# Weight sums in 22 half-width units, and two half tiles of the last norm turned inside the last pass

### Which function is being tuned?

```python
z = x @ w["w_in"]                 # gates, queries, keys, values of three branches
...                               # GLA, sliding window attention, memory attention, merge, w_o
x = layer_norm(ALPHA * x + mix, w["ln1_g"], w["ln1_b"])
f, conv_new = conv_ffn(x, conv_hist, w["w_up"], w["conv_w"], w["conv_b"], w["w_down"])
x = layer_norm(ALPHA * x + f, w["ln2_g"], w["ln2_b"])
```

### What does the change do?

The 11 steps of the weight sums become 22 units of half the columns (256 of 512 in each quarter), and `s_buf` becomes two halves used by turns. The load of unit n+1 is issued ahead of the sums of unit n, behind a wait for the stores of unit n-1, which had the same half; each half has its own pair of semaphores. Each unit still has two loads, four sums and four stores, each of half the bytes. At the end, the transposes of the complete halves of tiles 7 and 8 stand behind steps 7 and 9 of the last pass, and those of tile 6 behind step 5 in place of step 6.

```diff
-        def weight_sums(k):
-
-            a11, a21, a12, a22 = (s_buf[:, i // 2, 512 * (i % 2):512 * (i % 2) + 512] for i in range(4))
+        def s_quarters(n):
+            return tuple(s_buf[:, n % 2, 256 * i:256 * i + 256] for i in range(4))
+
+        def sums_in(n):
+
+            k, c = n // 2, 256 * (n % 2)
+            if n >= 2:
+                pool.wait_ge(s_stored[n % 2], 64 * (n // 2))
             for kh in range(2):
-                pool.dma_start(s_buf[:, kh, :], w_down[:, 11 * kh + k, :]).then_inc(s_landed, 16)
-            pool.wait_ge(s_landed, 32 * (k + 1))
+                pool.dma_start(s_buf[:, n % 2, 512 * kh:512 * kh + 512].rearrange("p (i c) -> p i c", i=2),
+                               w_down[:, 11 * kh + k, :].rearrange("p (i c) -> p i c", i=2)[:, :, c:c + 256]).then_inc(s_landed[n % 2], 16)
+
+        def weight_sums(n):
+
+            k, c = n // 2, 256 * (n % 2)
+            a11, a21, a12, a22 = s_quarters(n)
+            pool.wait_ge(s_landed[n % 2], 32 * (n // 2 + 1))
             pool.tensor_tensor(a22, a21, a22, ALU.add).then_inc(q.s_summed, 1)
-            pool.wait_ge(q.s_summed, 4 * k + 1)
+            pool.wait_ge(q.s_summed, 4 * n + 1)
             pool.tensor_tensor(a21, a11, a21, ALU.subtract).then_inc(q.s_summed, 1)
-            pool.dma_start(s_keep[0, :, k, :], a22).then_inc(s_stored, 16)
+            pool.dma_start(s_keep[0, :, k, c:c + 256], a22).then_inc(s_stored[n % 2], 16)
...
-            pool.wait_ge(q.s_summed, 4 * k + 4)
-            pool.dma_start(s_keep[3, :, k, :], a12).then_inc(s_stored, 16)
-            pool.wait_ge(s_stored, 64 * (k + 1))
+            pool.wait_ge(q.s_summed, 4 * n + 4)
+            pool.dma_start(s_keep[3, :, k, c:c + 256], a12).then_inc(s_stored[n % 2], 16)
 
         pool.wait_ge(q.prod_mm[1], 2 * NA)
-        for k in range(11):
-            weight_sums(k)
+        sums_in(0)
+        for n in range(22):
+            if n + 1 < 22:
+                sums_in(n + 1)
+            weight_sums(n)
...
-            if (ps, kk) in ((8, 1), (8, 2), (8, 6)):
-                p = {1: 4, 2: 5, 6: 6}[kk]
+            if (ps, kk) in ((8, 1), (8, 2), (8, 5)):
+                p = {1: 4, 2: 5, 5: 6}[kk]
...
-        for p in (7, 8):
-            pe.wait_ge(q.scaled, 9 + p - 1)
-            late_turn(p, range(4, KD)).then_inc(q.half_turned, 1)
+            if (ps, kk) in ((8, 7), (8, 9)):
+                p = {7: 7, 9: 8}[kk]
+                pe.wait_ge(q.scaled, 9 + p - 1)
+                late_turn(p, range(4, KD)).then_inc(q.half_turned, 1)
...
-        act.wait_ge(s_stored, 64 * 11)
+        act.wait_ge(s_stored[0], 64 * 11)
+        act.wait_ge(s_stored[1], 64 * 11)
```

More of the change, by code:

```diff
@@ L607, in bank_c @@
         return 2 + 4 * s
-    s_landed, s_stored = y_first, q.stored
+    s_landed, s_stored = (y_first, q.state_in), (q.stored, q.st_memk)
     d_landed = [w_landed[0], w_landed[1], h_landed[0], h_landed[1], rot_landed[0], rot_landed[1]]
@@ L997, in load_d @@
             if d == 22:
-                sp.wait_ge(s_stored, 64 * 11)
+                sp.wait_ge(s_stored[0], 64 * 11)
+                sp.wait_ge(s_stored[1], 64 * 11)
             src = {0: w_down[:, 11 + kk, 0:512], 1: w_down[:, kk, 0:512], 2: s_keep[1, :, kk, :], 3: s_keep[2, :, kk, :],
@@ L1074, in weight_sums @@
             pool.tensor_tensor(a22, a21, a22, ALU.add).then_inc(q.s_summed, 1)
-            pool.wait_ge(q.s_summed, 4 * k + 1)
+            pool.wait_ge(q.s_summed, 4 * n + 1)
             pool.tensor_tensor(a21, a11, a21, ALU.subtract).then_inc(q.s_summed, 1)
-            pool.dma_start(s_keep[0, :, k, :], a22).then_inc(s_stored, 16)
-            pool.wait_ge(q.s_summed, 4 * k + 2)
+            pool.dma_start(s_keep[0, :, k, c:c + 256], a22).then_inc(s_stored[n % 2], 16)
+            pool.wait_ge(q.s_summed, 4 * n + 2)
@@ L1079, in weight_sums @@
             pool.tensor_tensor(a11, a22, a11, ALU.subtract).then_inc(q.s_summed, 1)
-            pool.dma_start(s_keep[2, :, k, :], a21).then_inc(s_stored, 16)
-            pool.wait_ge(q.s_summed, 4 * k + 3)
+            pool.dma_start(s_keep[2, :, k, c:c + 256], a21).then_inc(s_stored[n % 2], 16)
+            pool.wait_ge(q.s_summed, 4 * n + 3)
             pool.tensor_tensor(a12, a12, a11, ALU.subtract).then_inc(q.s_summed, 1)
-            pool.dma_start(s_keep[1, :, k, :], a11).then_inc(s_stored, 16)
@@ L1084, in weight_sums @@
-            pool.wait_ge(q.s_summed, 4 * k + 4)
-            pool.dma_start(s_keep[3, :, k, :], a12).then_inc(s_stored, 16)
-            pool.wait_ge(s_stored, 64 * (k + 1))
+            pool.dma_start(s_keep[1, :, k, c:c + 256], a11).then_inc(s_stored[n % 2], 16)
+            pool.wait_ge(q.s_summed, 4 * n + 4)
+            pool.dma_start(s_keep[3, :, k, c:c + 256], a12).then_inc(s_stored[n % 2], 16)
         pool.wait_ge(q.prod_mm[1], 2 * NA)
-        for k in range(11):
-            weight_sums(k)
+        sums_in(0)
@@ L1140, in _ @@
         pool.dma_start(O["s_swa_v"][0, 0, 0:P - DEC], I["cache_swa_v"][0, 0, DEC:P]).then_inc(q.stored, 16)
-        pool.wait_ge(q.st_memk, 16)
+        pool.wait_ge(q.st_memk, 64 * 11 + 16)
         pool.dma_start(mk_s[:, :, :], I["cache_mem_k"][0, 0].rearrange("(t p) h d -> p t (h d)", p=P)).then_inc(q.sample_in, 16)
@@ L1432, in gla_tile @@
             if w < P:
-                pe.wait_ge(q.state_in, 16)
+                pe.wait_ge(q.state_in, 32 * 11 + 16)
             for h in range(H):
```

### What did one profiled run look like?

One profiled execution on the slowest core, in us unless ns is written; L12 is line 12 of the kernel. 1 busy time (PEld: TensorE's weight loads), 2 busy tenths in 40 slices (PEclk: granted clock), 3 DMA queues, 4 the chain that ended last, 5 costly groups with the idle time before them and its releaser, 6 DMA issues.

```text
span 1742.0 us, 32914 instructions
## 1 busy us (share of the span) xinstructions
PE 1699.8 (98%) x12449; PEld 1644.7 (94%) x12449; DVE 1144.1 (66%) x1669; ACT 774.2 (44%) x1492; POOL 314.1 (18%) x432
## 2 busy tenths in 40 slices
PE   9999997999999999999999999999999999999996
PEld 8999997999999799989998889999999999999996
DVE  6665542466664766657656688777777777686685
ACT  6433331445442555554332145444554545544552
POOL 0044343000000200000000014333333332000022
PEclk9999998999999999999999999999999999999998
DMA  5366667532336411124554223222222222887532
GB/s 166 111 225 212 210 225 235 177 82 63 130 95 200 145 50 49 34 77 127 148 170 146 85 71 100 81 73 73 73 74 87 83 73 86 279 303 245 182 120 79
DMA packets 194215, 228.51 MB, mean 131 GB/s; under 512 B 22437, under 2 KB 144614, under 8 KB 194118
## 3 DMA queue, kind: packets, MB, share of 16 engines
q1 hardware_dynamic: 185382, 197.47, 36.3%
q0 software_dynamic: 8736, 29.72, 4.8%
HBM read 166.49 MB, written 60.07 MB: 130 GB/s over the span
## 4 chain that ended last, share of the span: by engine, by line
PE 62%; DVE 3%; issue 2%; DMA 1%; SPq 1%; ACT 1%; POOL 1%; POOLq 0%; ACTq 0%; DVEq 0%
PE banks L1744 24%; PE banks L1797 12%; PE banks L1701 5%; PE banks L1242 5%; PE banks L1244 5%; PE banks L1243 5%; PE banks L1538 1%; PE banks L1555 1%; PE banks L1550 1%; PE banks L1518 1%; PE banks L1523 1%; DMA kpad<-gates_scratch 1%; DVE wo L2913 0%; PE banks L1712 0%; SPq L853 0%
## 5 line engine op out<-in xcount | busy, mean ns | idle before, releaser
L1242 PE MATMUL banks<-act_hi,w_hi 128*128 128x352 f32 (+1 forms) x672 | 224.5, 334 | 15.1 <-ACT gate_st L2016 12.7
L1744 PE MATMUL banks<-x_free_r,a_hi 128*128 128x256 f32 x1232 | 226.7, 282 | 0.8 <-DVE a_lo L3021 0.5
L1244 PE MATMUL banks<-act_hi,w_lo 128*128 128x352 f32 (+1 forms) x672 | 218.5, 325 | 0.0
L1243 PE MATMUL banks<-act_lo,w_hi 128*128 128x352 f32 (+1 forms) x672 | 218.5, 325 | 0.0
L1744 PEld LDWEIGHTS banks<-x_free_r,a_hi 128*128 128x128 f32 x1232 | 190.1, 188 | 1.3 <-DVE x_free_r L3047 0.7
L1744 PE MATMUL banks<-xs_hi,a_hi 128*128 128x274 f32 x616 | 178.8, 290 | 1.7 <-DVE xs_lo L3047 1.0
L1744 PE MATMUL banks<-xs_lo,a_hi 128*128 128x274 f32 x616 | 178.4, 290 | 0.0
L1744 PE MATMUL banks<-xs_hi,a_lo 128*128 128x274 f32 x616 | 178.3, 289 | 0.0
L1797 PE MATMUL banks<-b_hi,d_hi 128*128 128x238 f32 (+1 forms) x616 | 177.3, 288 | 0.3 <-DVE b_lo L3175 0.3
L1797 PE MATMUL banks<-b_hi,d_lo 128*128 128x238 f32 (+1 forms) x616 | 176.6, 287 | 0.0
L1797 PE MATMUL banks<-b_lo,d_hi 128*128 128x238 f32 (+1 forms) x616 | 176.4, 286 | 0.0
(11 more groups left out here) (358 smaller groups left out, 4353.0 us busy)
## 6 DMA issues: line engine op xcount, KB each, us to landing
w_raw<-in_w_in SPq DMA_DIRECT2D x80, 256.0 KB, 3.8
b_raw<-h_keep SPq DMA_DIRECT2D x77, 265.0 KB, 4.1
gate_in<-gates_scratch SPq DMA_DIRECT2D x24, 529.0 KB, 3.7
h_keep<-conv SPq DMA_DIRECT2D x22, 530.0 KB, 2.7
gates_scratch<-zu SPq DMA_DIRECT2D x11, 1058.0 KB, 8.1
s_buf<-in_w_down POOLq DMA_DIRECT2D x22, 512.0 KB, 4.4
s_keep<-s_buf POOLq DMA_DIRECT2D x44, 256.0 KB, 4.0
w_raw<-in_w_up SPq DMA_DIRECT2D x44, 256.0 KB, 3.8
```

The lines of the kernel that those rows point to most:

```text
L1242: pe.matmul(out, hi, b_hi, start=start, stop=False)
L1243: pe.matmul(out, hi, b_lo, start=False, stop=False)
L1244: return pe.matmul(out, lo, b_hi, start=False, stop=stop)
L1744: last = pe.matmul(out, a[j][:, k, :], x[s][j][:, k, :], start=fresh and k == 0 and n_ == 0, stop=k == 3 and n_ == 2, skip_group_check=True)
```

### How long did it take before?

| what | before |
| --- | --- |
| median of three runs | 1744.07 us (1744.04 to 1746.93) |
| the profiled execution, its own time | 1743.84 us |
| its span | 1742.0 us |
| TensorE matmul busy | 1699.8 us (98%) |
| VectorE / ScalarE / GpSimd busy | 1144.1 / 774.2 / 314.1 us |
| granted TensorE clock, mean | 0.992 |
| first load of the weight sums issued | 85.98 us |
| first `gate_out` after the sums starts | 291.49 us |

### What was expected?

TensorE was taken to set the time, waiting 12.7 us behind the weight sums. Sums 11 us later, perhaps less where the lock slips, and 1.5 us back at the end made +8 us: 1752 us, between 1734 and 1767.

### What happened to the run time?

Run time went up by 0.83%.

| what | before | after |
| --- | --- | --- |
| median of four runs | 1744.61 us (1744.04 to 1746.93) | 1758.66 us (1757.11 to 1763.36) |
| ratio, 95% interval | | 1.0083 (1.0061 to 1.0104) |
| the profiled execution, its own time | 1743.84 us | 1763.36 us |
| its span | 1742.0 us | 1761.6 us |
| TensorE matmul busy | 1699.8 us | 1701.5 us |

The kernel became slower by 14 us in the medians. The profiled execution of after is the slowest of its four, so the two spans differ by more, 19.6 us.

A forecast was written before the change was run, and what follows sets the result against it.

The forecast's parts named there:

- collision: In the weight sums: SyncE's store of the projection meets the sums' last store, once per chunk of about 20.6 us.
- A unit costs 8.4 us undisturbed, 185 us for all 22, and the load is hidden.: GpSimd's weight sums: 1.3 us of load issues, 4.9 of sums and store issues, 2.2 for stores per unit.
- Undisturbed, 185 us against 205 before, so the units would end near 275 us and the loss can only come from disturbance.: Weight sums: 22 units of 8.4 us take 185 us against 205 before, ending near 275 us if undisturbed.
- The loop locks to two units per chunk of the projection, behind the store of the projection.: Weight sums during the projection: 10.3 us a unit, about 19 units done when the projection ends near 280 us.
- The strongest way to the other side: the small stores slip past and the whole wait goes, 1729 us.: Weight sums: stores slip past the projection's, units keep 8.4 us, TensorE's wait goes, 1729 us; chance of faster 0.26.
- The sums end near 303 us, 11 us later.: End of the weight sums: units left after the projection end near 303 us, 11 us later, perhaps less.
- The early transposes give back about 1.5 us.: End of the kernel: statistics of 1.2 us pass before the last additions, which begin near TensorE's last matmul; 1.5 us back.
- The sum is +8 us.: Whole kernel: sums 11 us later, perhaps less, and about 1.5 us back at the end, giving 1752 us.

### Why was the prediction right, and where its reasons were wrong?

The forecast was slower, 1752 us against 1744.61 before; measured were 1758.66. The direction and the place were right: TensorE's one long wait, behind the weight sums, grew from 12.7 to 31.4 us, and nothing else of this size changed. The sign was in part luck: it was worked out from a collision that turned out not to be what made the change slower. Below, a unit is the two loads, four sums and four stores of half the columns, and a chunk is the stretch of about 20.6 us in which TensorE makes one more part of the first projection, which SyncE then stores (1058 KB) beside GpSimd's own transfers.

**Main cause.** Half the width does not halve what GpSimd pays for a step, and taking turns hides only the loads. The 22 half-width units without turns took 1817.3 us and lengthened TensorE's wait from 12.7 to 87.4 us, by 74.7. In GpSimd's rows that is load issues +19.9 us, store issues +25.0, sums +7.2, waits for loads +26.6 and waits for stores -2.5. The turns gave back 56.0, and 18.7 remained: the waits for loads fell from 78.1 to 2.2 us, but those for stores grew from 53.2 to 73.0. So the changed kernel against the kernel before has load issues +19.9 us, store issues +24.8, sums +6.9 and waits for stores +17.3, against waits for loads of -49.3. GpSimd's time is on the path: three small additions more in every unit, 40 us in all, lengthened TensorE's wait by 32.3 us. It does not follow that each issue saved would be won: with two stores of two quarters in place of four of one the store issues fell by 17.2 us, but GpSimd waited 14.4 us more for the sums, and TensorE's wait was 35.6 us.

- *A unit costs 8.4 us undisturbed, 185 us for all 22, and the load is hidden.* Right for the single unit, with terms off by up to 0.4 us that cancel: the trace shows 5.2 us of sums and store issues, 1.8 for the stores, 1.4 of load issues, and 2.2 us of waiting for loads in all. No run came near 185 us for all 22: they took 224.
- *Undisturbed, 185 us against 205 before, so the units would end near 275 us and the loss can only come from disturbance.* This is the step that failed. It set undisturbed units against the disturbed steps of the kernel before. With the projection's store cut to 32 columns, the kernel before took about 176 us for all its sums (86.9 to 263.4, its last store being issued at 261.0 and a store landing 2.4 us behind its issue in the median) and lost its stall all but entirely (1.0 us), at 1732.4 us; the changed kernel with the same cut took 212 us (85.7 to 297.6), still had a stall of 19.1 us, and came to 1750.3 us. Like with like, the change is dearer.
- *The loop locks to two units per chunk of the projection, behind the store of the projection.* The trace of the kernel after looks like it: while the projection runs, pairs of units take 19.9 to 21.3 us, and every second unit waits about 5 us. But with that store all but gone pairs still took 19 to 20 us. The collision is a part of the waits in both kernels (25 us of them before, 16 after), and cutting it leaves a gap of 18 us between the two kernels; it is not what made the change slower. What holds the rest of the waits, perhaps the weight loads of the projection, no run isolates; with all of them at their shortest in both kernels the sums of the changed kernel would still be 22 us longer, as an estimate.
- *The strongest way to the other side: the small stores slip past and the whole wait goes, 1729 us.* Even without the projection's store to slip past, the wait did not go, so this way was not open.
- *The sums end near 303 us, 11 us later.* Mis-sized: 309.5 us, 18 later. One wait of 6.3 us for the stores near 231 to 237 us, and two of about 4.7 us between 271 and 288 us, behind the projection's last store and the loads that follow it, were not in the sum.
- *The early transposes give back about 1.5 us.* Right in sign: the part behind the last matmul is 3.2 us shorter for 1.0 us of transposes ahead of it. With this part alone the kernel took 1743.6 us against 1745.4, ratio 0.9993 (0.9983 to 1.0003), so in the times it stays within noise.
- *The sum is +8 us.* Its two terms, 11 us later and 1.5 back, add up to 9.5; the rest was left for a lock that slips. The medians are 14 us apart, so nothing was saved in this way.

The Trainium skill, in "DMA: Bandwidth & Descriptors", section "Anatomy of one DMA — SWDGE (gpsimd) path", has a DMA issued from GpSimd cost about 2.0 us fixed plus its bytes at 436 GB/s, most of the fixed part for the receipt of the write. By that rule a store of 256 KB takes 2.6 us and one of 128 KB 2.3, as estimates. The traces agree to 0.2 us: the median from issue to landing is 2.4 us for 256 KB, in the kernel before with the projection's store cut, and 2.1 for 128 KB, in the changed kernel. Half the bytes saved 0.3 us of each store, so two waits at their shortest (1.8 us each) take more than one (2.35).

### What carries over to other kernels?

Before splitting a step to overlap its transfers, add up what it pays per DMA for the issue on its own engine, and count that again for the smaller pieces (here the store issues doubled, and the load issues rose from 11.9 to 31.8 us); only what remains of the hidden wait is gain. A double buffer hides the load only: where the refill of a half waits for stores that the same engine has only just issued, that completion stays in the loop (20 waits of 73.0 us in all here, 10 of 55.7 before). An order with the refill behind the next unit's first sums, whose data have already landed, might hide it; no run tried it. And a sum must set undisturbed against undisturbed, or disturbed against disturbed: a run of the old kernel with the suspected collision taken away gives the number to compare with.

### What did the runs show of the hardware?

- The loads of half the bytes took longer to issue from GpSimd: 728 ns in place of 547, with 256 runs of 1 KB in place of 128 runs of 4 KB. A store of 128 runs took 0.54 to 0.58 us at either size (256 or 128 KB), and one of 256 runs (256 KB) 0.73; the load of the recurrent state behind the sums, of 512 runs (256 KB), took 0.77 to 0.78. Among these DMAs the issue goes by the number of runs, not by bytes.
- A sum of half the columns took 0.75 us against 1.30 (the means of the third and fourth sum), so it keeps more than half of the time.
- The projection's store of 1058 KB holds up the stores of the sums: when it was cut, their waits fell by 25.1 us in the kernel before and by 16.2 in the changed one. Its own median to landing rose from 8.1 to 9.8 us with the change; whether the sums' stores or their loads lengthen it is not shown.
